# Even layer of an encoder trunk as one sequence of weight groups, attentions by blocks of both heads, split weights of the output projections by tile

**Profile.** How to read it: one execution, slowest core, us unless ns; L and a number is a source line. 1 busy time by engine, 2 the same in 40 slices (tenths; PEclk the granted TensorE clock), 3 DMA queues, 4 the chain that set the end, 5 groups by cost and what they waited for, 6 DMA issues and landing times.

```text
span 1458.9 us, 19831 instructions
## 1 busy us (share of the span) xinstructions
PE 1391.2 (95%) x6775; PEld 1138.7 (78%) x6775; DVE 843.6 (58%) x1235; ACT 619.7 (42%) x865; POOL 181.2 (12%) x177
## 2 busy tenths in 40 slices
PE   5979999899989999999999999999999999999996
PEld 4769878677767888888888777777778888888874
DVE  5666675566655666435555556667556664355542
ACT  4333232355543444223334566666444442233342
POOL 1031033011222100000001312122220000000011
PEclk9979979899989999999999999999999999999998
DMA  6421011012323642333313422324223323334132
GB/s 190 147 58 30 20 39 30 15 44 58 115 58 102 171 131 73 107 108 92 110 54 90 129 71 82 89 70 112 76 58 98 103 72 107 109 87 114 55 90 58
DMA packets 218642, 124.80 MB, mean 86 GB/s; under 512 B 6048, under 2 KB 215435, under 8 KB 218341
## 3 DMA queue, kind: packets, MB, share of 16 engines
q1 hardware_dynamic: 213744, 112.54, 27.4%
q0 software_dynamic: 3664, 11.58, 2.8%
q10 hardware_dynamic: 1188, 0.08, 0.1%
HBM read 119.94 MB, written 9.48 MB: 89 GB/s over the span
## 4 chain that ended last, share of the span: by engine, by line
PE 86%; DVE 5%; ACT 5%; issue 3%; DMA 1%; POOL 0%; ACTq 0%; DVEq 0%; SPq 0%; POOLq 0%
PE acc L619 24%; PE acc L620 23%; PE acc L621 23%; PE R L720 4%; ACT wh L373 2%; PE R L874 2%; PE R L863 1%; PE R L846 1%; PE R L658 1%; PE R L847 1%; PE R L740 1%; DVE wl L377 1%; DVE cta L1362 1%; PE R L718 1%; DMA xin<-in_x 1%
## 5 line engine op out<-in xcount | busy, mean ns | idle before, releaser
L619 PE MATMUL acc<-mh,wh 128*128 128x512 f32 x1120 | 456.4, 408 | 9.5 <-DVE ml L1315 5.4
L621 PE MATMUL acc<-mh,wl 128*128 128x512 f32 x1120 | 442.0, 395 | 0.0
L620 PE MATMUL acc<-ml,wh 128*128 128x512 f32 x1120 | 441.4, 394 | 0.0
L377 DVE TENSOR_TENSOR wl<-raw,wh 128x2048 fp32r<-128x2048 f32 x116 | 251.8, 2171 | 135.8 <-ACT wh L373 135.7
L373 ACT ACTIVATE wh<-raw 128x2048 fp32r<-128x2048 f32 x116 | 210.1, 1811 | 145.7 <-PE acc L621 144.3
L619 PEld LDWEIGHTS acc<-mh,wh 128*128 128x128 f32 x1120 | 213.9, 191 | 56.0 <-issue 9.2
L621 PEld LDWEIGHTS acc<-mh,wl 128*128 128x128 f32 x1120 | 213.1, 190 | 46.2
L620 PEld LDWEIGHTS acc<-ml,wh 128*128 128x128 f32 x1120 | 214.0, 191 | 41.5 <-issue 2.6
L494 POOL TENSOR_TENSOR ssum<-ssum,sq 128x512 f32<-128x512 f32 x32 | 52.0, 1624 | 716.8 <-ACT sq L1007 716.1
L619 PE MATMUL acc<-ah,wh 128*128 128x512 f32 x352 | 137.7, 391 | 0.4 <-DVE wl L377 0.3
L621 PE MATMUL acc<-ah,wl 128*128 128x512 f32 x352 | 137.0, 389 | 0.0
(11 more groups left out here) (285 smaller groups left out, 1780.5 us busy)
## 6 DMA issues: line engine op xcount, KB each, us to landing
raw<-in_ffn_w_in SPq DMA_DIRECT2D x88, 512.0 KB, 5.0
raw<-in_even_w_in SPq DMA_DIRECT2D x24, 512.0 KB, 5.2
raw<-in_ffn_w_out SPq DMA_DIRECT2D x32, 384.0 KB, 4.1
raw<-in_ffn_w_out SPq DMA_DIRECT2D x32, 320.0 KB, 3.6
raw<-in_odd_w_qkv SPq DMA_DIRECT2D x16, 512.0 KB, 4.5
rel_bias_extended<-rel_bias_rows POOLq DMA_DIRECT2D x16, 320.0 KB, 4.0
raw<-in_even_w_out SPq DMA_DIRECT2D x8, 512.0 KB, 4.6
raw<-in_odd_w_qkv SPq DMA_DIRECT2D x16, 256.0 KB, 3.1
```

The lines of the kernel that those rows point to most:

```text
L377: nc.vector.tensor_tensor(wl[s][:, 0:n], raw[s][:, 0:n], wh[s][:, 0:n].bitcast(F32), ALU.subtract).then_inc(sem(f"w_tail{s}"), 1)
L619: nc.tensor.matmul(o, ah_, bh_, start=first, stop=False)
L620: nc.tensor.matmul(o, ah_, bl_, start=False, stop=False)
L621: return nc.tensor.matmul(o, al_, bh_, start=False, stop=last)
```

**Timings so far.**

| what | value |
|---|---|
| median of three runs | 1458.18 us (1453.2 to 1458.56) |
| the profiled execution, its own time | 1460.56 us |
| its span in the trace | 1458.9 us |
| TensorE matmuls (PE) busy | 1391.2 us, 95% of the span |
| VectorE (DVE) busy | 843.6 us, 58% |
| ScalarE (ACT) busy | 619.7 us, 42% |
| GpSimd (POOL) busy | 181.2 us, 12% |
| mean granted clock of TensorE | 0.964 of full |

**Computes.**

```python
for i in range(2):
    if i == 0:                                   # even layer
        h = rmsnorm(x, even_norm_mix)
        dn_qkv, dn_a, dn_b, dn_gate, fq, fk, fv = split_cols(h @ even_w_in, IN0_SPLITS)
        dn_qkv = silu(causal_dwconv(dn_qkv, even_dn_conv))          # 4 taps
        o_a = gated_deltanet(...)                # 4 heads of 128, chunks, triangular solve, running state
        o_a = rmsnorm(o_a, even_dn_norm) * silu(dn_gate)
        o_b = diff_attention(rope(fq), rope(fk), fv, lam)           # 4 heads: softmax(q1 k1) - lam softmax(q2 k2)
        o_b = rmsnorm(o_b, even_diff_subln) * (1 - lam_init)
        x = x + concat([o_a, o_b]) @ even_w_out
    else:                                        # odd layer
        cq, ck, cv = split_cols(rmsnorm(x, odd_norm_mix) @ odd_w_qkv, (1024,) * 3)
        x = x + chunk_band_attention(cq, ck, cv, odd_rel_bias) @ odd_w_out      # 16 heads of 64
    x = x + conv_gated_mlp(rmsnorm(x, ffn_norm[i]), ...)            # 1024 -> 2 * 2816 -> 1024
out = rmsnorm(x, final_norm)
```

**Patch.** The filler of the even layer becomes one chain of groups: the delta heads' units, the differential heads' units and the even output projection, from which each step takes a fixed number, so that a pair or head can take groups of any later one. The units are loaded as queries and keys of both heads first, then values and gates; each delta pair's normalisation at its end is moved into the next pair (or the first differential head). Attention goes block by block for both maps or heads: scores are three matmuls over 64 rows for each (head by head, head by tail, tail by head), the two in turn on the two halves of the partitions; the tails of queries and keys come from VectorE, none from GpSimd. A differential head's two maps are joined by one operation and not normalised; the norm behind it takes the sum in. The odd layer's attention gets the same form. The second units of both output projections are split into head and tail by tile. Triangular masks of the delta heads are folded into the block masks.

```diff
+        def half_split_act(act, s, g):
+            act.wait_ge(sem(f"raw_full{s}"), 32 * (g + 1))
+            act.wait_ge(sem(f"tile_full{s}"), 2 * g)
+            nc.scalar.activation(wh[s][:, 0:ONE], raw[s][:, 0:ONE], ACT.Copy).then_inc(sem(f"half_head{s}"), 1)
+            nc.scalar.activation(wh[s][:, ONE:], raw[s][:, ONE:], ACT.Copy).then_inc(sem(f"w_head{s}"), 1)
+
+        def half_split_dve(dve, s, g, half_, n):
+            if half_ == 0:
+                dve.wait_ge(sem(f"half_head{s}"), n + 1)
+            else:
+                dve.wait_ge(sem(f"w_head{s}"), g + 1)
+            w = slice(half_ * ONE, (half_ + 1) * ONE)
+            nc.vector.tensor_tensor(wl[s][:, w], raw[s][:, w], wh[s][:, w].bitcast(F32), ALU.subtract)\
+                .then_inc(sem(f"w_tail{s}" if half_ else f"half_tail{s}"), 1)
...
+            def features(s, g, mov, tiles=2, kn=KD, norm=None, srcwait=None, halves=None):
+
+                if halves is None:
+                    begin(s, g)
+                else:
+                    pe.wait_ge(sem(f"half_tail{s}"), halves + 1)
+                    pe.wait_ge(sem(f"acc_free{s}"), 2 * g)
...
                             srcwait(k)
+                        if halves is not None and (t, k) == (1, 0):
+                            pe.wait_ge(sem(f"w_tail{s}"), g + 1)
...
+            def give(gen, n):
+
+                for _ in range(n):
+                    if next(gen, 0) == 0:
+                        return
+                    given[0] += 1
+
+            def upto(gen, n):
+                give(gen, max(0, n - given[0]))
...
+                give(fill, 4)
+                step(4, "qk", "kh", "qh", ["rq"])
+                step(4, "ktok", "kh", None)
+
+                two, one_ = (2, 1) if p == 0 else (1, 1)
+                step(two, "At", "A", None, need=[("A_E", 4 * p + 1)])
+                step(two, "A2", "At", "A", ["At"])
+                step(two, "A2t", "A", "At")
...
+            def scores(ph, i, b, n):
+
+                r = [job(ph, f"s{2 * b + m}", i) for m in (0, 1)]
+                if b == 0:
+                    pe.wait_ge(sem("q_tail"), n + 1)
+                    pe.wait_ge(sem("k_tail"), n + 1)
+                w = slice(0, (b + 1) * P)
+                for step, (x_, y) in enumerate(((0, 0), (0, 1), (1, 0))):
+                    for m in (0, 1):
+                        ins = nc.tensor.matmul(r[m][:, w], qs[x_][half[m], b * P:(b + 1) * P], ks[y][half[m], w],
+                                               start=(step == 0), stop=(step == 2))
+                        if step == 2:
+                            done(ins, ph, f"s{2 * b + m}", i)
+
+            def values(ph, i, g, src):
...
+            def diff_head(i, fill):
+
+                ph = f"diff{i}"
+
+                def turned(b):
+                    pe.wait_ge(sem("pn_diff"), 4 * i + b + 1)
+                    r = job(ph, f"t{b}", 0)
+                    done(turn(r, 0, pr[b % 2][0], b), ph, f"t{b}", 0)
+
+                g = (4, 4, 4, 4, 3, 3) if i < NH - 1 else (3, 3, 3, 3, 2, 2)
+                scores(ph, 0, 0, i)
+                give(fill, g[0])
+                if i:
+                    diff_rows(i - 1)
+                else:
+                    post_rows(1)
+                values(ph, 0, UNIT["diff"] + i, vf)
+                scores(ph, 0, 1, i)
+                give(fill, g[1])
+                turned(0)
+                scores(ph, 0, 2, i)
+                give(fill, g[2])
+                turned(1)
+                scores(ph, 0, 3, i)
+                give(fill, g[3])
+                turned(2)
+                if i < NH - 1:
+                    rope_products(i + 1)
+                give(fill, g[4])
+                turned(3)
+                give(fill, g[5])
+                o = job(ph, "pv", 0)
+                read(pe, ph, "t3", 0)
+                for b in range(NB):
+                    for k in range(b + 1):
+                        at = TURNED[b] + k * P
+                        last = nc.tensor.matmul(o[:, b * P:(b + 1) * P], av[:, k, :], pT[:, at:at + P],
+                                                start=(k == 0), stop=(k == b))
+                done(last, ph, "pv", 0)
...
-            def out_terms(base, heads, last, srcwait):
-
...
+            def out_terms(base, parts, srcwait, rest):
+
+                for n, heads in enumerate(parts):
+                    for s, t in ((0, 0), (0, 1), (1, 0), (1, 1)):
+                        ws = [w[s][:, :].rearrange("p (t k n) -> p t k n", t=2, k=KD) for w in (wh, wl)]
+                        if n == 0 and t == 0:
+                            begin(s, base)
+                        if n == 0 and (s, t) == (1, 1):
+                            pe.wait_ge(sem("rest_tail"), rest)
                         for k in heads:
                             if (s, t) == (0, 0):
                                 srcwait(k)
                             ins = mm3(acc[2 * s + t][:, :], ws[0][:, t, k, :], ws[1][:, t, k, :],
-                                      oh[:, k, :], ol[:, k, :], k == 0, k == last)
-                            if k == last:
+                                      oh[:, k, :], ol[:, k, :], k == 0, k == KD - 1)
+                            if k == KD - 1:
                                 ins.then_inc(sem(f"tile_full{s}"), 1)
                             yield
...
-            dn_pair(1, attn_units(UNIT["diff"]))
-            rope_products(-1)
-            with pe.Fori(0, NH - 1) as i:
-                attention("diff", i, attn_units(i + (UNIT["diff"] + 1)))
+            run(first)
...
 
-            attention("diff", NH - 1, out_terms(UNIT["out0"], (0, 1, 2, 4, 5, 6, 3), KD - 1, heads_wait), more=False)
-            out_rest(UNIT["out0"], KD - 1, heads_wait)
+            out0 = UNIT["out0"]
+            fill = chained(dn_units(1), dn_units(2), dn_units(3), *(attn_units(UNIT["diff"] + i) for i in range(NH)),
+                           out_terms(out0, (range(6), (6,)), heads_wait, 1))
+            dn_pair(0, fill)
+            upto(fill, 68)
+            dn_pair(1, fill)
+            upto(fill, 120 + AHEAD)
+            post_sums(1)
+            for i in range(NH):
+                diff_head(i, fill)
+                if i < NH - 1:
+                    upto(fill, 120 + 24 * (i + 1) + AHEAD)
+                else:
+                    give(fill, 4)
+                diff_sums(i)
+            give(fill, 100)
+            diff_rows(NH - 1)
+            run(out_terms(out0, ((), (7,)), heads_wait, 1))
+            for s in (0, 1):
+                run(features(s, out0 + 1, (oh, ol), halves=0))
             mlp_layer(0, 1)
...
+            def stack(ph, i):
+
+                for n, (name, src) in enumerate((("q", aq), ("k", ak)) if ph == "diff" else (("q", o_aq), ("k", o_ak))):
+                    if ph == "diff":
+                        act.wait_ge(sem("roped"), 2 * i + n + 1)
+                    else:
+                        act.wait_ge(sem("acc_free0"), 2 * i + (2 * UNIT["odd"] + n + 1))
+                    A((qs, ks)[n][0], src[:, :], ACT.Copy).then_inc(sem(name + "_head"), 1)
...
+            def both_tails(ph, i):
+
+                for name, src, (head, tail) in (("q", aq if ph == "diff" else o_aq, qs),
+                                                ("k", ak if ph == "diff" else o_ak, ks)):
+                    dve.wait_ge(sem(name + "_head"), (i if ph == "diff" else i + NH) + 1)
+                    V.tensor_tensor(tail, src[:, :], head.bitcast(F32), ALU.subtract).then_inc(sem(name + "_tail"), 1)
+
...
+                def difference(b):
+                    w = (b + 1) * P
+                    dve.wait_ge(sem("exp_diff"), 8 * i + 2 * b + 2)
+                    if b or i:
+                        dve.wait_ge(sem("pn_diff"), 4 * i + b)
+                    V.reciprocal(rr[:, 1:2], rs[:, 2 * b + 1:2 * b + 2]).then_inc(sem("nrm_diff"), 1)
+                    dve.wait_ge(sem("nrm_diff"), 8 * i + 2 * b + 1)
+                    V.scalar_tensor_tensor(out=rr[:, 2:3], in0=rr[:, 1:2], scalar=rs[:, 2 * b:2 * b + 1],
+                                           in1=lamc[:, :], op0=ALU.mult, op1=ALU.mult).then_inc(sem("nrm_diff"), 1)
+                    dve.wait_ge(sem("nrm_diff"), 8 * i + 2 * b + 2)
+                    V.scalar_tensor_tensor(out=pr[b % 2][0][:, 0:w], in0=pr[b % 2][1][:, 0:w], scalar=rr[:, 2:3],
+                                           in1=pr[b % 2][0][:, 0:w], op0=ALU.mult, op1=ALU.add)\
+                        .then_inc(sem("pn_diff"), 1)
+
...
-                        units_split_dve(dve, s, i + (base + 1))
+                        if i == 0:
+                            half_split_dve(dve, s, base + 1, 0, norm // 2)
+                            half_split_dve(dve, s, base + 1, 1, norm // 2)
+                        else:
+                            units_split_dve(dve, s, i + (base + 1))
                         for t in (0, 1):
```

(153 more changed lines are left out.)

1030 lines of the change are left out of this document (491 added, 539 removed), and 7 rows, old and new, of the table _DN.

**Estimate beforehand.** TensorE is the bound where the change acts, losing idle time and granted clock at seams. 24 us from three seams and 8 us from smaller gaps and the split by tile, 32 us together, gave 1426 us, range 1402 to 1456 us.

**After the run.** The edit saved 1.7% of the run time.

The changed kernel took 1432.47 us (median of four runs, 1428.69 to 1437.28) against 1458.12 us: a ratio of 0.9832, 95% interval 0.9802 to 0.9862, 25.6 us faster. The traced execution is the slowest of the four (1437.28 us, span 1435.6 us, mean granted clock 0.973 against 0.977 to 0.982 in the others), so its stages read some microseconds long.

What follows compares the result with a forecast made beforehand.

Steps and rivals of the forecast that it cites:

- the seams of the even mixer: Ends of the first and second delta pairs and the last differential head: 24 us expected back from these three.
- The seam between the second pair and the heads: End of the second delta pair: 6.8 us of clock missing, 5.9 us idle; the filler chain closes it nearly wholly.
- The start of the first pair: Misses 8.4 us of clock and 7.7 us waiting for VectorE; stays, since both heads' convolutions precede the first step.
- the change of the scores: Two matmuls become three half-height ones: over twelve pairs 7 us less if halves overlap, else 13 us more; taken as nought.
- the seam between the two delta pairs: End of the first delta pair: 8.4 us of clock missing, 1.7 us idle; the filler chain closes it nearly wholly.
- the ends of the heads: Counted only as smaller gaps in the heads, which together with the split by tile were to give 8 us.
- waits for the norm's diagonal: 5.5 us for the last norm's diagonal, within the three seams' idle times; the filler chain takes them off the path.
- The last head: Its end misses 8.0 us of clock and idles 6.6 us; a dependent chain stays, only half is given back.
- three stretches of 40 us: Even mixer stretches at seams: 37 us lost in all, some 32 us without counting idle time at low clock twice.
- GpSimd's key tails: TensorE's 6.7 us of waits for them, within the seams' idle times; the filler chain takes them off the path.
- The odd layer: Its attention, apart from the scores, is bound by TensorE and stays as it is.

**Why the prediction was right in direction and range, and where its steps missed.**

**The main cause.** The change is faster because in the even layer TensorE no longer stands between its stages with nothing to do: the matmul that spreads a norm over the partitions comes behind the next stage's first fillers (groups of the weight products that do not depend on it), and eight filler groups of the next head are done before that head starts. With these matmuls of the second delta pair and of the first three differential heads put back at their ends and four groups carried over instead of eight, the kernel took 1460.22 us, as slow as before the change (1454.24 us on the same chip, a ratio of 1.0046 against the changed kernel's 0.9832), with every other part of the change in place. With only the heads' matmuls put back it took 1441.28 us, with only four groups carried over 1439.41 us, against 1432.47 us.

**What held of the argument.** The prediction looked for TensorE's idle time and for the low granted clock behind it, at the seams of the even mixer. Idle time and clock together (length less busy time times clock) fell there by 21.6 of the 25.9 us that the mixer became shorter. The seam between the second pair and the heads was to close nearly wholly and fell from 10.4 to 2.9 us. The start of the first pair was to stay; it lost 11.9 us before and 13.9 us after (12.1 and 12.3 us in two later traces whose work is the same there). The prediction took the change of the scores as nought, between 7 us less where the two halves of the array overlap and 13 us more where they run one after the other. They overlap. Two 64x512 products start as one row and the next two follow 0.35 and 0.24 us later, as in this timeline of an odd pair's last block after the change:

```profile
873.39 0.51 PE L878 MATMUL R<-ksh,qsh 64*128 64x512 f32 x2
873.74 0.40 PE L878 MATMUL R<-kst,qsh 64*128 64x512 f32 x2
873.98 0.40 PE L878 MATMUL R<-ksh,qst 64*128 64x512 f32 x2
874.30 0.50 PE L625 MATMUL acc<-mh,wh 128*128 128x512 f32 x1
```

That is 0.91 us for both heads. Before, one head alone took 0.55 us from its first score to the filler behind it (1026.53 to 1027.08 us), so two took 1.1 us:

```profile
1026.53 0.48 PE L846 MATMUL R<-kh,qs 128*128 128x512 f32 x1
1026.85 0.39 PE L847 MATMUL R<-kl,qs 128*128 128x512 f32 x1
1027.08 0.39 PE L619 MATMUL acc<-oh,wh 128*128 128x512 f32 x1
```

The Trainium skill, TensorEngine Tiling (Array Packing), Key Properties, says that different tiles of the array can execute their weight loads and matmuls in parallel; the trace agrees, with 0.24 us for two products of 64 rows where one of 128 rows takes 0.23 us.

**The step that failed: the seam between the two delta pairs.** The prediction took it to close nearly wholly (8.4 us of clock and 1.7 us of idle time there). It cost 9.7 us before and 9.6 us after (8.1 and 8.2 us in the traces of two later kernels whose work is the same up to there). The norm's matmul did move away, but the second pair's first sums came earlier than ScalarE's squares of its keys, with four filler groups between: TensorE waited 2.0 us, and then ran at half clock (1.2 instead of 2.4 GHz) for some 16 us, with 32 matmuls of one column, sixteen of 128x128 and eight of four columns (sums and decays, as the trace counts them) next in line. With eight more fillers there, taken from later steps of the second pair, the wait went and the seam cost 3.4 us, and two waits of 1.2 and 1.0 us came where the fillers were missing; that run took 1428.75 us, too near to 1432.47 us to be called faster by the time alone.

**The term that was too small: the ends of the heads.** They were put, together with the output projection's split by tile (which was not tried alone), at 8 us of smaller gaps. The ends of the first three heads had cost 12.1 us before and cost nothing after. The prediction had also read the 5.5 us of waits for the norm's diagonal as idle time of its three seams; two of these four waits, 1.4 us each, lie outside, at the ends of the first two heads (319.3 and 350.6 us). The mechanism was the one forecast, a short wait and half clock behind it; its size was not: 2.1 to 2.2 us of idle time cost 3.6 to 4.9 us at each end.

**The last head, and a sum.** The prediction put the loss in its three stretches of 40 us (180 to 220, 260 to 300 and 380 to 420 us of the kernel before) at some 32 us; length less busy time times clock gives 9.7, 11.7 and 13.3 us, 34.7 us in all. And the third stretch (380 to 420 us) holds two seams, the end of the third head (4.9 us) and that of the last (8.1 us), so the half of it that was expected back was not the last head's alone. The last head's seam went from 8.1 to 6.1 us. The chain from the last sums to the output projection's last terms still makes TensorE wait 1.5 us for the diagonal and 2.3 us for the last tail, with no filler in these waits.

**The key tails.** The prediction held that the chain of fillers takes the 6.7 us of waits for GpSimd's key tails off the path, although the change also moves the tails to VectorE. That step held: with the tails put back on GpSimd (1.27 us each) and the fillers as they are, the kernel took 1429.68 us, no slower, and TensorE had no wait for them.

**The odd layer.** It was expected to stay, and grew by 3.2 us. Its scores are shorter, but the values' transposes stood right ahead of the first turned probabilities in the same bank, so TensorE waited 0.7 us for ScalarE's copy in each of eight pairs, 5.6 us in all. With the transposes moved ahead of four fillers the kernel took 1418.6 us, and its odd layer 252.5 us between its two norms' sums instead of 260.3, against 257.1 before the change: the attention's new form saves time there, and one place in the order had hidden it.

Added up from the traces: 12.1 us from the ends of the heads, 7.5 us from the seam between the second pair and the heads, 2.0 us from the last head, 4.3 us of busy time whose source is not shown, less 3.2 us in the odd layer, which leaves about 23 us, the difference of the two spans (1458.9 and 1435.6 us). The forecast had 32 us, some 10 us of it from a seam that stayed open and some 4 us too few at the heads; that 1432.47 us lies near the 1426 us forecast is in part luck, since these two errors partly cancel, and so do the 4.3 us and the 3.2 us, which it had at nought.

**What to carry to other kernels.**

Where one engine sets the time and works through stages with dependent chains, keep a stock of independent work across each stage's end: put the last small product of a stage behind the first work of the next, and let the next stage's inputs be some groups ahead of it. Price a gap on TensorE by its wait and the half clock behind it, not by the wait alone. After a rewrite that should save time and does not, look in the list of waits for a new short one that comes once in every turn.

**What the runs showed of the hardware that was not expected.**

The granted clock can fall where TensorE had not waited at all, but it did so in some traces only. In the changed kernel's trace sixteen matmuls of one column (the trace has two for each of eight float32 sums) took from 277.94 to 279.7 us, without idle time; from 280.9 us on the fillers started 0.43 us apart instead of 0.23 us, and only at 284.2 us they were back:

```profile
277.94 1.84 PE L670 MATMUL R<-cst,dn_A 128*128 128x1 f32 x16
...
280.52 0.60 PE L626 MATMUL acc<-ml,wh 128*128 128x512 f32 x1
280.92 0.63 PE L627 MATMUL acc<-mh,wl 128*128 128x512 f32 x1
281.35 0.63 PE L625 MATMUL acc<-mh,wh 128*128 128x512 f32 x1
```

In three other traces whose work up to there is in the same order (the odd pairs' values turned earlier, the key tails on GpSimd, the heads' norm matmuls at the heads' ends) the clock stayed at 1.00 at this place. The first of them:

```profile
274.49 1.84 PE L670 MATMUL R<-cst,dn_A 128*128 128x1 f32 x16
...
277.08 0.39 PE L626 MATMUL acc<-ml,wh 128*128 128x512 f32 x1
277.31 0.39 PE L627 MATMUL acc<-mh,wl 128*128 128x512 f32 x1
277.53 0.39 PE L625 MATMUL acc<-mh,wh 128*128 128x512 f32 x1
```

So what made the difference is not shown. A fall without a wait also came at the second delta pair's start, in the run with more fillers there, at the end of 48 such matmuls in a row: the granted clock was 0.57 from 176 to 184 us, with TensorE busy all the time. Sixteen matmuls of one column start within 1.77 us (277.94 to 279.71 us), 0.11 us each, and six transposes of 128x128 in the same trace within 0.58 us (1008.61 to 1009.19 us), 0.10 us each. The Trainium skill, TensorEngine Tiling (Array Packing), Instruction Overhead, says that a matmul of one column takes as long as one of sixty; the trace agrees in that the one of a single column is not cheaper than one of 128. How long a dip lasts differs between runs of the same order of work: at the seam between the delta pairs TensorE was at half clock for 15.5 us from the end of its wait in the changed kernel's trace (172.85 to 188.4 us) and for 13.4 us where only the odd layer had been edited (170.25 to 183.7 us).
